# Router's first half inside the mixer block, expert 0 gathered on its own, three more expert slots loaded over mixer buffers

## The chip, the cores and the metric

One Trainium2 chip, and on it one core. The metric is the device time of one execution of the whole program in microseconds; each version was executed three times and the median is compared. All data are fp32.

## The reference, cut to what matters

A sequence of 256 tokens of width 1024 passes a mixer, then an expert layer with expert-choice routing, then two further layers. The change touches the end of the mixer and the start of the expert layer:

```python
def first_block(x, ...):
    ...
        x = x + _mixer(...)            # ends in  merged @ w_out
        x = x + _expert_choice_ffn(...)
...
def _expert_choice_ffn(x, norm_g, w_router, w_e_gate, w_e_up, w_e_down):
    xn = _rmsnorm(x, norm_g)
    aff = jax.nn.softmax((xn @ w_router).astype(jnp.float32), axis=-1)
    cap = CAPACITY_FACTOR * S // N_EXPERTS          # 32 tokens an expert, 16 experts
    gate, idx = lax.top_k(jnp.swapaxes(aff, 1, 2), cap)
    xg = xn[bidx, idx]
    h = (jax.nn.silu(jnp.einsum('becd,edf->becf', xg, w_e_gate))
         * jnp.einsum('becd,edf->becf', xg, w_e_up))
    yo = jnp.einsum('becf,efd->becd', h, w_e_down) * gate[..., None].astype(xg.dtype)
    return jnp.zeros((B, S, D), yo.dtype).at[bidx, idx].add(yo)
```

Each expert has three matrices of 1024 x 1536 or 1536 x 1024.

## The kernel before, in words

The program is a row of blocks, one for each stage: `mixer`, `experts`, `gmlp`, two `swiglu`, an attention and a last norm. In a block each engine has its own list of instructions, ordered by semaphores; a block ends when all engines have come to its end, and buffers of the block are given up with it. Tokens lie on the 128 partitions in T = 2 tiles.

**Mixer.** Its dense products run through a stream of weight granules (`Stream`): SyncE loads a granule into `mix_ring` (L138), ScalarE and VectorE split it into two fp32r parts (L147, L157), TensorE makes three products of each (L169 to L171). `steps` is one list that all engines follow: granules in order, the evacuation of a block of columns behind its last granule, and the small steps hung to a granule with `put`. The last granules are those of `w_out`, halves `out0` and `out1` in turns; `mturn` turns the merged branches (L880). L959 adds the branches into `merged`; the second time that this is done for the last branch, `merged_ready` is 2. L968 adds a half of the result to `x`.

**Weights of the experts.** An expert's weights are NS = 10 slots: 0 to 3 of the gate matrix, 4 to 7 of the up matrix, 8 and 9 of the down matrix, two halves of it, each twice as large (L1211). Slots 0 to 3 lie in `m.ring`, which the mixer's early buffers share, so for expert 0 SyncE loads slot 0 ahead of the mixer's last granule and 1 to 3 behind it. Slots 4 to 9 lie in `e_ring`, which is allocated in the `experts` block; SyncE issues them for expert 0 once the mixer block has ended, and a small table `late` behind the first of them. From then on there is one place for each slot: slot i of the next expert is issued when TensorE has counted `used` for slot i of this one (L1211 behind its wait).

**Router.** TensorE turns `x` (L224, in the helper `turn_tokens`); ScalarE and VectorE evacuate it with the gain as `xnT` (L1299, L1419); TensorE makes the logits (L1335). ScalarE sums the squares (L200), GpSimd makes `rstd` (L206, L208), ScalarE makes `xshi`, the high part of the normed tokens (L1303), VectorE `xslo`, the low part (L1423). Then the maximum (L1427, L1428), the exponential (L1306), the scaling (L1430, L1432), the transposes of the affinities (L1340), and behind them four products with the identity that put `x` into the PSUM accumulators (L1344). VectorE copies the turned affinities (L1435) and picks 32 tokens an expert: four rounds of an eight-fold maximum and a replacement (L1438, L1440), then eight operations that break ties and number the chosen tokens (L1442 to L1449). TensorE turns the numbers (L1347), VectorE makes the one-hot `hot` (L1454) and its product with the affinities `hotg` (L1458).

**Gather.** One-hot products fetch the tokens of all 16 experts at once, high and low part, fp32r, 32 matmuls of 512 columns (L1356), with token columns read at a stride of eight as weights; the results go to `xgT` and, for expert 0, to `xgs` (L1312 to L1313, L1463 to L1464).

**Loop over the experts.** TensorE turns the expert's gates (L1372), then the hidden part: gate and up products slot by slot, in four column groups of 32 (L1380), silu and product on ScalarE and VectorE (L1320, L1468), three transposes (L1386), their copy (L1470), the down products of slots 8 and 9 (L1395), their evacuation (L1322, L1472), and two times two products that add the result to the accumulators (L1365). GpSimd takes the next expert's tokens and gates (L1483, L1491).

## Time and profile before

| what | value |
|---|---|
| median of 3 executions | 1588.63 us (1588.58 to 1588.75) |
| the profiled execution | 1586.74 us |
| its span, first to last instruction | 1584.9 us |
| TensorE busy | 1325.2 us (84%) |
| VectorE busy | 516.7 us (33%) |
| ScalarE busy | 521.8 us (33%) |
| GpSimd busy | 222.5 us (14%) |
| mean granted TensorE clock | 0.935 |
| read from HBM | 445.10 MB, 282 GB/s over the span |

The busy shares are means over stages with different limits. The page's strip of 40 slices shows the DMA engines at nine tenths and 426 GB/s from the tenth slice to the twenty-fourth, which is the expert stage; the mixer before it and the layers behind it move far less. [...] Times of a timeline count from the span's start.

### The profile page before, as it was taken

Reading aid. Unit: us, or ns where it says so; the run is one execution under the profiler, and the core shown is the slowest. Engines: PE = TensorE matmul, PEld = TensorE weight load, DVE = VectorE, ACT = ScalarE, POOL = GpSimd, SP = SyncE. Lnnn points to the kernel's source line nnn. Section 1 sums busy time; section 2 is a strip of 40 time slices with the busy share of each in tenths; the row PEclk is TensorE's granted clock in tenths of the full one; section 3 lists DMA queues with packets and bytes.
Section 4 is the critical chain, followed back from the end, with each engine's and each line's share of the span. In section 5 each row is a group of like instructions: output and inputs, shape, how many; then the busy total and the mean of one; then the engine's idle time right before and its main releaser. Section 6 shows DMA issues by size and latency. Waiting matters only on the chain. (4 is left out here: it accounts for less than half of the span.)

```text
span 1584.9 us, 17985 instructions
## 1 busy us (share of the span) xinstructions
PE 1325.2 (84%) x7072; PEld 847.7 (53%) x7072; DVE 516.7 (33%) x881; ACT 521.8 (33%) x785; POOL 222.5 (14%) x133
## 2 busy tenths in 40 slices
PE   7999999687777666666666666999999999999998
PEld 7778888532222112222222111677888877778886
DVE  5887767500000000000000000463333436643333
ACT  6656653311110000111110100644434457554442
POOL 0010000000000000000000000473222162223221
PEclk9999999898877778899889999999999999999999
DMA  8664447799999999999999999754655554355650
GB/s 241 174 173 120 114 136 282 317 375 426 426 426 426 426 426 426 427 426 426 426 426 426 426 426 421 277 162 162 204 189 177 168 186 142 106 186 185 188 170 27
DMA packets 122778, 446.73 MB, mean 282 GB/s; under 512 B 8680, under 2 KB 61288, under 8 KB 98160
## 3 DMA queue, kind: packets, MB, share of 16 engines
q1 hardware_dynamic: 121104, 445.29, 73.7%
q10 hardware_dynamic: 1632, 0.88, 0.2%
q8 instruction: 26, 0.43, 0.1%
q14 instruction: 16, 0.13, 0.0%
HBM read 445.10 MB, written 1.05 MB: 282 GB/s over the span
## 5 line engine op out<-in xcount | busy, mean ns | idle before, releaser
L1395 PE MATMUL ps<-sb_e_ring,sb_hT 128*32 128x512 f32 x768 | 196.1, 673 | 60.6 <-DMA sb_e_ring<-w_e_down 59.7
L1380 PE MATMUL ps<-sb_e_ring,sb_consts 128*32 128x384 f32 x1024 | 114.2, 574 | 113.2 <-DMA sb_e_ring<-w_e_up 113.2
L169 PE MATMUL ps<-net_whi,sb_xhi 128*128 128x512 f32 x480 | 190.5, 397 | 4.3 <-DVE sb_xlo L242 3.3
L171 PE MATMUL ps<-net_whi,sb_xlo 128*128 128x512 f32 x480 | 187.6, 391 | 0.0
L170 PE MATMUL ps<-net_wlo,sb_xhi 128*128 128x512 f32 x480 | 187.3, 390 | 0.0
L1322 ACT ACTIVATE sb_xs<-ps 128x512 f32<-128x512 f32 x16 | 9.6, 597 | 458.1 <-PE ps L1395 458.1
L1395 PEld LDWEIGHTS ps<-sb_e_ring,sb_hT 128*32 128x32 f32 x768 | 49.4, 122 | 198.0 <-issue 182.0
L1764 ACT ACTIVATE net_whi<-sb_ring 128x2048 fp32r<-128x2048 f32 x64 | 122.4, 1915 | 64.0 <-PE ps L171 61.8
L1468 DVE TENSOR_TENSOR sb_sg<-ps,sb_sg 128x384 f32<-128x384 f32 x16 | 8.9, 557 | 386.3 <-PE ps L1380 386.3
L1380 PEld LDWEIGHTS ps<-sb_e_ring,sb_consts 128*32 128x32 f32 x1024 | 30.1, 120 | 192.2 <-DMA sb_e_ring<-w_e_up 158.0
L1777 POOL TENSOR_TENSOR net_wlo<-sb_ring,net_whi 128x2048 fp32r<-128x2048 f32 x20 | 92.2, 4609 | 215.4 <-ACT net_whi L1764 215.4
L1777 DVE TENSOR_TENSOR net_wlo<-sb_ring,net_whi 128x2048 fp32r<-128x2048 f32 x44 | 101.0, 2295 | 51.0 <-ACT net_whi L1764 51.0
L169 PE MATMUL ps<-mix_whi,sb_xhi 128*128 128x512 f32 (+2 forms) x272 | 108.6, 399 | 2.2 <-DVE mix_wlo L157 2.2
L1380 PE MATMUL ps<-sb_ring,sb_consts 128*32 128x384 f32 x1024 | 88.8, 489 | 22.0 <-DMA sb_ring<-w_e_gate 12.2
L157 DVE TENSOR_TENSOR mix_wlo<-sb_mix_ring,mix_whi 128x1024 fp32r<-128x1024 f32 (+2 forms) x82 | 94.4, 1164 | 37.2 <-ACT mix_whi L147 36.8
L171 PE MATMUL ps<-mix_whi,sb_xlo 128*128 128x512 f32 (+2 forms) x272 | 104.8, 385 | 0.0
L170 PE MATMUL ps<-mix_wlo,sb_xhi 128*128 128x512 f32 (+2 forms) x272 | 104.6, 385 | 0.0
L169 PEld LDWEIGHTS ps<-net_whi,sb_xhi 128*128 128x128 f32 x480 | 90.5, 189 | 24.0 <-DVE net_wlo L157 3.0
L171 PEld LDWEIGHTS ps<-net_whi,sb_xlo 128*128 128x128 f32 x480 | 90.4, 188 | 19.4
L170 PEld LDWEIGHTS ps<-net_wlo,sb_xhi 128*128 128x128 f32 x480 | 90.6, 189 | 18.0
L1483 POOL COPY sb_hotgs<-sb_xs 128x256 f32 (+1 forms) x16 | 6.4, 400 | 629.2 <-PE ps L1380 612.3
L1472 DVE COPY sb_xs<-ps 128x512 f32<-128x512 f32 x16 | 11.1, 691 | 248.0 <-PE ps L1395 248.0
(350 smaller groups left out, 1991.1 us busy)
## 6 DMA issues: line engine op xcount, KB each, us to landing
sb_ring<-w_e_gate SPq DMA_DIRECT2D x64, 1536.0 KB, 38.4
sb_e_ring<-w_e_up SPq DMA_DIRECT2D x64, 1536.0 KB, 38.9
sb_e_ring<-w_e_down SPq DMA_DIRECT2D x32, 3072.0 KB, 37.2
...
```

What stands on the lines that cost most here:

```text
L157: eng.tensor_tensor(self.lo[:, g % self.lo_bufs, 0:n], self.ring[:, g % self.slots, 0:n], self.hi[:, g % self.hi_bufs, 0:n].bitcast(F32), ...
L169: pe.matmul(out, hi, whi, start=start, stop=False)
L170: pe.matmul(out, hi, wlo, start=False, stop=False)
L171: return pe.matmul(out, lo, whi, start=False, stop=stop)
L1322: act.activation(ysb[:, 0:BANK], ps[:, DOWN[0], :], ACT.Copy).then_inc(y_act, 1)
L1380: mm = pe.matmul(ps[j * CAP:(j + 1) * CAP, GATE if i < 4 else UP, 0:FJ], xgs[:, k, :], place(i)[:, q * E_FF + j * FJ:q * E_FF + (j + 1) * FJ],
L1395: mm = pe.matmul(ps[j * CAP:(j + 1) * CAP, DOWN[h], :], hT[:, b, j * CAP:(j + 1) * CAP], place(i)[:, q, b * D + h * BANK:b * D + (h + 1) * ...
L1468: dve.tensor_tensor(hs[:, :], ps[:, UP, 0:FJ], sg[:, :], ALU.mult).then_inc(h_ready, 1)
L1472: dve.tensor_copy(ysb[:, BANK:], ps[:, DOWN[1], :]).then_inc(y_dve, 1)
L1483: pool.tensor_copy(hotgs[:, :, :, :], hotg[:, :, bass.ds(e, 1), :].to_broadcast([P, T, J, CAP])).then_inc(xgs_ready, 1)
L1764: act.activation(st.hi[:, g % st.hi_bufs, 0:n], st.ring[:, g % st.slots, 0:n], ACT.Copy).then_inc(st.hi_ready, 1)
L1777: eng.tensor_tensor(st.lo[:, g % st.hi_bufs, 0:n], st.ring[:, g % st.slots, 0:n], st.hi[:, g % st.hi_bufs, 0:n].bitcast(F32), ALU.subtract ...
```

## The change

In the mixer's block, eight transposes of x's first half stand behind the second-last `out1` granule, and behind the last one eight logit products of that half, eight transposes of the second half and its logits. `xnT` now lies in `xs`. The squares are summed by halves on ScalarE, GpSimd adds the two and makes `rstd`, all in the mixer block; a last Exp on ScalarE there is of a dummy value. Mixer buffers `conv`, `qkT`, `decay`, `amat`, `irow` (one slot) and `sel`, `u`, `gt` (two slots) move to a new `ring2`, and three more slots of expert 0, 4 to 6, are loaded over them from within the mixer block: slot 4 behind `yblo`, slots 5 and 6 behind `merged_ready`. `e_ring` holds slot 7 and the two down slots.

In the experts' block, `xshi`, `xslo` and the copy of the affinities are gone; the selection marks chosen tokens by a fourth replacement, and one comparison, one scan and one product take the place of eight operations. Expert 0's tokens are gathered first, by fp32 products of `x` itself with a one-hot of 32 columns that carries `rstd`, into one PSUM bank, and one VectorE product makes `xgs`. The other 15 experts are gathered by 16 fp32 products of 480 columns between expert 0's hidden part and its down part. In the loop the turned gates and their copy come behind the hidden part, and GpSimd takes the tokens ahead of the gates.

```diff
+        conv, qkT = late_room(P, 4, SEQ), late_room(P, 2, SEQ)
+        decay, amat = late_room(P, 6 * P), late_room(P, T, SEQ)
+        irow = late_room(2 * A_HEADS, SEQ)
+        assert used2[0] == SLOT
+        sel = late_room(8, 8, P)
+        u, gt = late_room(P, T, B_W), late_room(P, T, 2, D)
...
+        put("out1", 2, "xturn", 0)
+        put("out1", 3, "logits", 0)
+        put("out1", 3, "xturn", 1)
+        put("out1", 3, "logits", 1)
...
             for i in range(1, EARLY):
+                if i == RING:
+                    sp.wait_ge(yblo, 4)
+                elif i == RING + 1:
+                    sp.wait_ge(merged_ready, 2)
                 load_expert(sp, m, I, 0, i)
...
+                elif what == "xturn":
+                    for t in range(T):
+                        if v == 0:
+                            act.wait_ge(*evac_at["out0"][0])
+                        else:
+                            act.wait_ge(x1_ready, t + 1)
+                        act.activation(ps[:, zbanks(f"out{v}")[t], :], m.x[:, t, v * BANK:(v + 1) * BANK], ACT.Square,
+                                       accum_out=m.sumsq2[:, v, t:t + 1]).then_inc((x0_squared, m.sumsq_ready)[v], 1)
+                    for c in (4 * v, 4 * v + 1):
+                        act.wait_ge(m.xturn_ps, 4 + c // 2 + 1)
+                        act.activation(xnT[:, c, :], turned_ps(m, [SA, SB, SC, SD], c), ACT.Copy,
+                                       scale=col(m, "ffn")[:, c:c + 1]).then_inc(xnT_act, 1)
+                    if v == 1:
+                        act.activation(m.warm[:, :], m.half[:, 0:1], ACT.Exp)
...
+                elif what == "xturn":
+                    if v == 0:
+                        pe.wait_ge(*evac_at["out0"][0])
+                    else:
+                        pe.wait_ge(x1_ready, T)
+                    for b in (2 * v, 2 * v + 1):
+                        for cc in range(2):
+                            for t in range(T):
+                                c = 2 * b + cc
+                                mm = pe.transpose(ps[:, (SA, SB, SC, SD)[b], cc * SEQ + t * P:cc * SEQ + (t + 1) * P],
+                                                  m.x[:, t, c * P:(c + 1) * P], m.ident)
+                        mm.then_inc(m.xturn_ps, 1)
+                elif what == "logits":
+                    pe.wait_ge(m.wr_in, 16)
+                    pe.wait_ge(x0_squared, T)
+                    pe.wait_ge(xnT_act, 2 * v + 2)
+                    pe.wait_ge(xnT_dve, 2 * v + 2)
+                    for t in range(T):
+                        for c in range(4 * v, 4 * v + 4):
+                            mm = pe.matmul(ps[:, LOGIT, t * N_EXP:(t + 1) * N_EXP], xnT[:, c, t * P:(t + 1) * P], m.wr[:, c, :],
+                                           start=c == 0 and t == 0, stop=c == DC - 1 and t == T - 1)
+                    if v == 1:
+                        mm.then_inc(m.logits_ps, 1)
...
+                elif what == "xturn":
+                    for c in (4 * v + 2, 4 * v + 3):
+                        dve.wait_ge(m.xturn_ps, 4 + c // 2 + 1)
+                        dve.tensor_scalar(xnT[:, c, :], turned_ps(m, [SA, SB, SC, SD], c), col(m, "ffn")[:, c:c + 1], None,
+                                          ALU.mult).then_inc(xnT_dve, 1)
...
+            pool.wait_ge(m.sumsq_ready, 2 * T)
+            link(pool.tensor_tensor(m.sumsq[:, :], m.sumsq2[:, 0, :], m.sumsq2[:, 1, :], ALU.add))
+            norm_pool(pool, m, 1)
...
+SLOT = GK * E_FF
+RING, RING2 = 4, 3
+EARLY = RING + RING2
...
         def _(act):
...
-            act.wait_ge(m.rstd_ready, 2)
-            for t in range(T):
-                act.activation(xshi[:, t, :], m.x[:, t, :], ACT.Copy, scale=m.rstd[:, t:t + 1]).then_inc(xshi_ready, 1)
...
+            def hidden(e):
+                act.wait_ge(used, e * NS + 4)
+                act.activation(sg[:, :], ps[:, GATE, 0:FJ], ACT.Silu).then_inc(sg_ready, 1)
+            def out(e):
+                act.wait_ge(g_ps, e + 1)
+                act.activation(gs, ps[:, UP, 0:SEQ], ACT.Copy).then_inc(gs_ready, 1)
+                act.wait_ge(y0_ps, e + 1)
+                act.activation(ysb[:, 0:BANK], ps[:, DOWN[0], :], ACT.Copy).then_inc(y_act, 1)
+            hidden(0)
             for c in range(0, DC, 2):
                 act.wait_ge(gather_ps, c + 1)
-                act.activation(xgs[:, c, :], ps[:, 4 + c % 4, 0:CAP], ACT.Copy, scale=gain[:, c:c + 1])
-                act.activation(xgT[:, c, :], ps[:, 4 + c % 4, :], ACT.Copy, scale=gain[:, c:c + 1]).then_inc(xg_act, 1)
...
+                act.activation(xgT[:, c, CAP:], ps[:, DOWN[c % 2], CAP:], ACT.Copy, scale=gain[:, c:c + 1]).then_inc(xg_act, 1)
+            out(0)
+            with act.Fori(1, N_EXP) as e:
+                hidden(e)
+                out(e)
...
         def _(pe):
-            turn_tokens(pe, m, m.x, NBANKS)
-            pe.wait_ge(m.wr_in, 16)
-            for t in range(T):
-                for c in range(DC):
...
-                    mm = pe.matmul(ps[:, LOGIT, t * N_EXP:(t + 1) * N_EXP], xnT[:, c, t * P:(t + 1) * P], wr[:, c, :],
-                                   start=c == 0, stop=c == DC - 1)
-            mm.then_inc(logits_ps, 1)
             pe.wait_ge(aff_ready, T)
...
-            pe.wait_ge(slot_ready, 1)
+            pe.wait_ge(rank_ready, 1)
             for t in range(T):
-                mm = pe.transpose(ps[:, SLOT, t * N_EXP:(t + 1) * N_EXP], affT[:, t * P:(t + 1) * P], m.ident[0:N_EXP, 0:N_EXP])
-            mm.then_inc(slot_ps, 1)
-            pe.wait_ge(xslo_ready, T)
-            pe.wait_ge(hot_ready, T)
+                mm = pe.transpose(ps[:, RANK, t * N_EXP:(t + 1) * N_EXP], rank[:, t * P:(t + 1) * P], m.ident[0:N_EXP, 0:N_EXP])
+            mm.then_inc(rank_ps, 1)
+            pe.wait_ge(hot0_ready, 1)
             for c in range(DC):
-                if c >= 4:
...
                 for t in range(T):
-                    for part in (xshi, xslo):
-                        mm = pe.matmul(ps[:, 4 + c % 4, :], part[:, t, :].rearrange("p (q k) -> p k q", k=DC)[:, c, :],
-                                       hot[:, t, :, :].rearrange("p e c -> p (e c)"),
-                                       start=t == 0 and part is xshi, stop=t == T - 1 and part is xslo)
-                mm.then_inc(gather_ps, 1)
-            pe.wait_ge(xg_act, DC // 2)
-            pe.wait_ge(xg_dve, DC // 2)
+                    mm = pe.matmul(ps[:, FIRST, c * CAP:(c + 1) * CAP], by_rows(m.x[:, t, :])[:, c, :], hot0[:, t, :],
+                                   start=t == 0, stop=t == T - 1)
+            mm.then_inc(first_ps, 1)
...
+            def out(e):
                 pe.wait_ge(h_ready, e + 1)
                 for b in range(FB):
                     mm = pe.transpose(ps[:, GATE, b * P:(b + 1) * P], hs[:, :].rearrange("c (p b) -> c b p", b=FB)[:, b, :], m.ident)
                 mm.then_inc(hT_ps, 1)
+                pe.wait_ge(hotgs_ready, e + 1)
+                for t in range(T):
+                    mm = pe.transpose(ps[:, UP, t * P:(t + 1) * P], hotgs[:, t, :, :].rearrange("p j c -> p (j c)"), m.ident)
+                mm.then_inc(g_ps, 1)
...
+            hidden(0)
+            pe.wait_ge(hotr_ready, 1)
+            for c in range(DC):
+                if c >= 2:
+                    pe.wait_ge((xg_act, xg_dve)[c % 2], c // 2)
+                for t in range(T):
+                    mm = pe.matmul(ps[:, DOWN[c % 2], CAP:], by_rows(m.x[:, t, :])[:, c, :],
+                                   hotr[:, t, 1:, :].rearrange("p e c -> p (e c)"), start=t == 0, stop=t == T - 1)
+                mm.then_inc(gather_ps, 1)
+            pe.wait_ge(xg_act, DC // 2)
+            pe.wait_ge(xg_dve, DC // 2)
+            out(0)
+            with pe.Fori(1, N_EXP) as e:
+                hidden(e)
+                out(e)
...
-            gain = col(m, "ffn")
-            for c in BY_DVE:
-                dve.wait_ge(m.xturn_ps, 4 + c // 2 + 1)
-                dve.tensor_scalar(xnT[:, c, :], turned_ps(m, NBANKS, c), gain[:, c:c + 1], None, ALU.mult).then_inc(xnT_dve, 1)
             dve.wait_ge(m.rstd_ready, 2)
-            for t in range(T):
-                dve.wait_ge(xshi_ready, t + 1)
-                dve.scalar_tensor_tensor(xslo[:, t, :], m.x[:, t, :], m.rstd[:, t:t + 1], xshi[:, t, :].bitcast(F32),
-                                         ALU.mult, ALU.subtract).then_inc(xslo_ready, 1)
-
-            dve.wait_ge(logits_ps, 1)
...
-            src = affT
+            src = ps[0:N_EXP, AFF, 0:SEQ]
             for r in range(CAP // 8):
-                link(dve.max(top8[:, :], src[:, :]))
-                if r < CAP // 8 - 1:
-                    link(dve.match_replace(work[:, :], top8[:, :], src[:, :], -1.0))
-                    src = work
...
+                link(dve.max(top8[:, r, :], src))
+                link(dve.match_replace(work[:, :], top8[:, r, :], src, -1.0))
+                src = work[:, :]
+            link(dve.tensor_scalar(sel[:, :], work[:, :], -1.0, None, ALU.is_equal))
+            link(dve.tensor_tensor_scan(rank[:, :], one, sel[:, :], 0.0, ALU.mult, ALU.add))
+            dve.tensor_tensor(rank[:, :], rank[:, :], sel[:, :], ALU.mult).then_inc(rank_ready, 1)
+            dve.wait_ge(rank_ps, 1)
             dve.wait_ge(late_in, 16)
+            ranks = [ps[:, RANK, t * N_EXP:(t + 1) * N_EXP] for t in range(T)]
+            link(dve.tensor_copy(rank0[:, :], ps[:, RANK, 0:T * N_EXP].rearrange("p (t e) -> p e t", t=T)[:, 0, :]))
             for t in range(T):
...
+                ins = dve.tensor_scalar(hot0[:, t, :], late[:, :], rank0[:, t:t + 1], m.rstd[:, t:t + 1], ALU.is_equal, ALU.mult)
+            ins.then_inc(hot0_ready, 1)
             for t in range(T):
-                dve.tensor_tensor(hotg[:, t, :, :], hot[:, t, :, :].bitcast(F32), aff[:, t, :].unsqueeze(2).to_broadcast([P, N_EXP, CAP]),
+                ins = dve.tensor_tensor(hot[:, t, :, :], ranks[t].unsqueeze(2).to_broadcast([P, N_EXP, CAP]),
+                                        late[:, :].unsqueeze(1).to_broadcast([P, N_EXP, CAP]), ALU.is_equal)
+            link(ins)
+            dve.wait_ge(first_ps, 1)
+            dve.tensor_tensor(xgs[:, :, :], ps[:, FIRST, 0:DC * CAP].rearrange("p (k c) -> p k c", k=DC),
+                              gain.unsqueeze(2).to_broadcast([P, DC, CAP]), ALU.mult).then_inc(xgs_ready, 1)
+            for t in range(T):
+                ins = dve.tensor_scalar(hotr[:, t, :, :], hot[:, t, :, :], m.rstd[:, t:t + 1], None, ALU.mult)
+            ins.then_inc(hotr_ready, 1)
+            for t in range(T):
+                dve.tensor_tensor(hotg[:, t, :, :], hot[:, t, :, :], aff[:, t, :].unsqueeze(2).to_broadcast([P, N_EXP, CAP]),
                                   ALU.mult).then_inc(hotg_ready, 1)
...
+            def hidden(e):
...
+            hidden(0)
+            for c in range(1, DC, 2):
+                dve.wait_ge(gather_ps, c + 1)
+                dve.tensor_scalar(xgT[:, c, CAP:], ps[:, DOWN[c % 2], CAP:], gain[:, c:c + 1], None, ALU.mult).then_inc(xg_dve, 1)
+            out(0)
+            with dve.Fori(1, N_EXP) as e:
...
+            def take_next(e):
+                pool.wait_ge(used, e * NS + NGU)
+                pool.tensor_copy(xgs[:, :, :], xgT[:, :, bass.ds((e + 1) * CAP, CAP)]).then_inc(xgs_ready, 1)
+                pool.wait_ge(g_ps, e + 1)
+                take_hot(e + 1)
             pool.wait_ge(hotg_ready, T)
             take_hot(0)
+            pool.wait_ge(xg_act, DC // 2)
+            pool.wait_ge(xg_dve, DC // 2)
             with pool.Fori(0, N_EXP - 1) as e:
-                pool.wait_ge(used, e * NS + NGU)
-                take_hot(e + 1)
-                pool.tensor_copy(xgs[:, :, :], xgT[:, :, bass.ds((e + 1) * CAP, CAP)]).then_inc(xgs_ready, 1)
+                take_next(e)
...
+        with ExitStack() as first:
+            m.ring2 = first.enter_context(nc.sbuf_tensor("sb_ring2", [P, RING2 * SLOT], F32))
+            mixer(nc, m, I)
+            experts(nc, m, I, st)
```

## Rows read from the trace of the kernel before

**Rows 1.** Stretch table: busy us per engine (records), granted clock, DMA share, GB/s.

```profile
330.00:980.00 650.00, 445.80 (x2838) 136.33 (x2837) 27.65 (x46) 61.48 (x90) 10.47 (x29) 0.87 1.01 426
```

**Rows 2.** Stretch table, 10 us each, at the transition.

```profile
270.00:280.00 10.00, 10.00 (x46) 8.28 (x45) 4.30 (x5) 1.49 (x2) 0.00 (x0) 1.00 0.52 220
280.00:290.00 10.00, 8.35 (x58) 7.33 (x57) 3.04 (x6) 3.59 (x8) 0.00 (x0) 1.00 0.34 116
...
310.00:320.00 10.00, 8.09 (x48) 6.80 (x50) 3.64 (x8) 5.61 (x10) 0.00 (x0) 1.00 0.70 296
320.00:330.00 10.00, 9.32 (x118) 3.75 (x110) 0.56 (x1) 0.49 (x1) 0.68 (x2) 1.00 0.89 343
```

**Rows 3.** SyncE's timeline: start us, us, line, what is loaded, count.

```profile
285.67 0.33 SPq L1211 DMA_DIRECT2D sb_e_ring<-w_e_up  x1
...
320.28 4.18 SPq L1211 DMA_DIRECT2D sb_ring<-w_e_gate  x4
...
336.42 4.00 SPq L1211 DMA_DIRECT2D sb_e_ring<-w_e_down  x2
```

**Rows 4.** The page's DMA issues: KB each, us to landing.

```profile
sb_ring<-w_e_gate SPq DMA_DIRECT2D x64, 1536.0 KB, 38.4
...
sb_e_ring<-w_e_down SPq DMA_DIRECT2D x32, 3072.0 KB, 37.2
```

**Rows 5.** VectorE's timeline at the mixer's end: start us, us, [idle before <-releaser].

```profile
262.89 1.29 DVE L959 TENSOR_TENSOR sb_xs<-sb_xs,sb_u 128x512 f32<-128x512 f32 x2
...
284.10 1.29 DVE L968 TENSOR_TENSOR sb_x<-ps,sb_x 128x512 f32<-128x512 f32 x2 [4.15 <-PE ps L171]
```

**Rows 6.** TensorE's timeline, eight transposes between two granules.

```profile
266.69 1.04 PE L880 MATMUL ps<-sb_consts,sb_xs 128*128 128x128 f32 x8
```

**Rows 7.** Groups of weight loads, 286 to 317: busy us, mean ns | idle before.

```profile
L1335 PEld LDWEIGHTS ps<-sb_wr,sb_xgT 128*128 128x128 f32 x32 | 3.7, 192 | 0.0
...
L1356 PEld LDWEIGHTS ps<-sb_hot,sb_xshi 128*128 128x128 f32 x16 | 5.3, 331 | 1.8 <-issue 1.5
```

**Rows 8.** VectorE's timeline through the router.

```profile
286.82 1.75 DVE L1419 TENSOR_SCALAR sb_xgT<-ps,sb_cols 128x256 f32<-128x256 f32 x4 [1.43 <-PE ps L224]
...
294.92 0.18 DVE L1427 TENSOR_REDUCE sb_smx<-ps 128x2 f32<-128x32 f32 x1
...
297.43 0.41 DVE L1435 COPY sb_xs<-ps 16x256 f32<-16x256 f32 x1 [0.69 <-PE ps L1340]
297.88 0.42 DVE L1438 MAX8 sb_top<-sb_xs 16x8 f32<-16x256 f32 x1
...
298.84 0.42 DVE L1438 MAX8 sb_top<-sb_xs 16x8 f32<-16x256 f32 x1
...
303.94 0.68 DVE L1448 TENSOR_TENSOR_SCAN sb_xs<-sb_consts,sb_xs 16x256 f32<-16x256 f32 x1
...
305.45 1.29 DVE L1454 TENSOR_TENSOR sb_hot<-ps,sb_rows 128x512 fp32r<-128x512 f32 x2 [0.39 <-PE ps L1347]
```

**Rows 9.** TensorE's timeline: expert 0, and one slot of a later expert.

```profile
318.57 5.37 PE L1380 MATMUL ps<-sb_ring,sb_consts 128*32 128x384 f32 x64 [0.62 <-ACT sb_consts L1317]
...
329.78 0.61 PE L1386 MATMUL ps<-sb_consts,sb_sg 128*128 128x128 f32 x3 [0.68 <-DVE sb_sg L1468]
331.04 8.81 PE L1395 MATMUL ps<-sb_e_ring,sb_hT 128*32 128x512 f32 x48 [0.65 <-DVE sb_hT L1470]
...
390.84 2.79 PE L1380 MATMUL ps<-sb_e_ring,sb_consts 128*32 128x384 f32 x16 [2.03 <-DMA sb_e_ring<-w_e_up]
```

**Rows 10.** Timeline of weight loads, identity products of 512 columns.

```profile
300.12 0.19 PEld L1344 LDWEIGHTS ps<-sb_x,sb_consts 128*128 128x128 f32 x1 [0.24 <-issue]
300.55 0.19 PEld L1344 LDWEIGHTS ps<-sb_x,sb_consts 128*128 128x128 f32 x1 [0.24 <-issue]
```

**Rows 11.** Stretch table, 1 us each, around the clock's fall and rise.

```profile
292.00:293.00 1.00, 0.00 (x0) 0.00 (x0) 0.48 (x1) 1.00 (x2) 0.00 (x0) 0.90 0.96 407
...
299.00:300.00 1.00, 1.00 (x3) 0.42 (x2) 0.93 (x4) 0.00 (x0) 0.00 (x0) 0.69 0.98 418
```

139 lines of the change are left out of this document (52 added, 87 removed).

## The prediction

> **What bounds the kernel now.** I read first the stretch table from the end of the first half of the expert stage to its end: from 330 to 980 us the DMA engines are never idle and move 426 GB/s, while TensorE has work for 446 of 650 us [rows 1]. So an expert (8 slots of 1536 KB, 2 of 3072 KB [rows 4], 18.9 MB) costs 44.3 us of transfer whatever the engines do, a slot of 1536 KB costs 3.69 us, and only time in which nothing is transferred, at the transition from the mixer, can be won. Then I read that transition in stretches of 10 us [rows 2]. 270:280 moved 220 of 426 GB/s and 280:290 moved 116: the engines fell silent at 270 + 10 x 220/426 = 275.16 and were back at 290 - 10 x 116/426 = 287.28, a first gap of 12.1 us. By the same reading 310:320 and 320:330 give silence from 316.95 to 321.95, a second gap of 5.0 us. Together 17.1 us.
>
> The SyncE timeline says why [rows 3]. The remaining six slots of expert 0 are issued at 285.67, when the mixer block ends (its last addition ends at 284.10 + 1.29 = 285.39 [rows 5], 0.28 us earlier); data flow 1.61 us after the issue. And slot 0 of expert 1 goes at 320.28, when TensorE has used slot 0 of expert 0, 1.71 us after its first matmul at 318.57 [rows 9]; data flow 1.67 us after that. The first gap is thus set by the end of the block, the second by the router and the gather ahead of 318.57.
>
> **The change, part by part.** The sum is made on the profiled execution (span 1584.9 us, run 1586.74 us); the median of the runs shown is 1588.63, and I take the same difference off that.
>
> *Three slots early.* After the mixer's last granule SyncE now waits for yblo (long past) and for merged_ready at 2, which is the end of the last L959 addition, 262.89 + 1.29 = 264.18 [rows 5]. That is before 275.16, so slots 4 to 6 follow on without a gap and carry the transfers to 275.16 + 3 x 3.69 = 286.24. Nothing of the mixer is queued behind these waits: its last granule has been issued.
>
> *Block end.* What is added to the mixer's tail: eight transposes ahead of the last out1 granule cost TensorE 1.04 us [rows 6], so the last addition runs from 285.14 to 286.43. 16 logit records at the pace of their weight loads, 3.7/32 = 0.116 us [rows 7], run to 286.9 beside that addition; eight more transposes to 287.9; then ScalarE and VectorE each evacuate two 128x256 pieces at 1.75/4 = 0.44 us [rows 8] to 288.85; the second 16 records end at 290.7, the last result some 0.15 later. Squares (ScalarE, 286 to 287.4), the mean and power on GpSimd, and the Exp table load on ScalarE lie beside this. The transposes of x's first half, their squares and evacuations lie under the last granule; without that cover they would cost 1.04 + 0.9 us. Block end plus 0.28: SyncE issues slot 7 at 291.15, 5.5 us later than before, and data flow at 292.76. First gap: 292.76 - 286.24 = 6.5 us instead of 12.1. Slots 7 to 9 are 7.86 MB, 18.5 us: expert 0 is in at 311.2.
>
> *Router, second half.* In the trace of before it runs from the reduction at 294.92 to the first selection step at 297.43, 2.51 us [rows 8]; the copy there goes, the first maximum reads PSUM instead. Four rounds of maximum and replacement at 298.84 - 297.88 = 0.96 are 3.84 us; one comparison, about 0.4; scan and product 305.06 - 303.94 = 1.12 (the one-hot row at 305.45 waited 0.39 after the product); transposes 0.39 [rows 8]. That sum is 8.3 us where the same stretch took 10.5, and it starts at 291.15, right behind the block, because the xshi and xslo that stood between logits and reduction are gone: ranks at 299.4. Rank copy and two 128x32 one-hots are not in the trace; between 0.2 and the 1.29 of the two 128x512 ones, I take 0.6, near the small end since they have 1/16 of the elements: 300.0. The late table is issued behind slot 7 and must be in by 299.4; one slot's transfer from 292.76 leaves 2.9 us.
>
> *First gather.* 16 fp32 products, so 32 records by the pattern of the logits, with 128 weight columns read at a stride of eight. Lower bound: the logits' pace 0.116, 3.7 us. The strided weight loads of the gather of before took 331 ns where contiguous ones took 192 [rows 7]; I add that difference to the pace, 0.255 us, 8.2 us in all, and hold 0.34 each, 10.9 us, as the upper bound (no overlap at all). It ends at 308.2, one 128x256 product on VectorE makes xgs at 308.6. Slot 0 of expert 1 is issued 1.71 later, 310.3, and flows at 312.0: second gap 0.8 us instead of 5.0.
>
> [...]
>
> *Gather of the rest.* It now stands between expert 0's hidden part and its down part. 16 fp32 products of 480 columns are 32 records; at full clock such weights follow each other at 300.55 - 300.12 = 0.43 us for 512 columns [rows 10], so 0.403, 12.9 us. The stride is covered (0.33 under 0.40). Who waits: slots 8 and 9 of expert 1, which need the down part of expert 0. Hidden part 308.6 + 2 x 5.37 = 319.3; gather 332.2; last evacuation 333.1; transposes of h and their copy 331.04 - 329.78, about 1.3: 334.4 (the hotgs transposes hide under that copy); slot 8 is released 336.42 - 331.04 = 5.4 later [rows 3, 9], 339.8. Expert 1's first eight slots last from 312.0 to 341.5, and an issue is wanted 1.67 before that, at 339.8. That is on the edge: a third gap of 0.3 us, between 0 and 1.5.
>
> *No cost.* The loop from expert 1 on only reorders transposes and copies inside a stage that waits for DMA [rows 1]; without that cover the hotgs transposes would cost 0.4 us an expert. The fp32r halves vanish with the DVE and ACT work they needed. The end of the stage (last landing, down part, scatter) is unchanged.
>
> *Sum.* Before 12.1 + 5.0 = 17.1; after 6.5 + 0.8 + 0.3 = 7.6. Gain 9.5 us: span 1575.4, profiled run 1577.2, median 1588.63 - 9.5 = 1579.1 us.
>
> **The rivals.** [...]
>
> *The gather of the rest at half clock (the slower side).* 0.86 us per record, 25.6 us: slot 8 of expert 1 is released 12.7 us later, the third gap is 13.0, the total 20.3, and the time 1588.63 + 3.2 = 1591.8 us. It decides from a gather of 12.9 + 9.5 = 22.4 us. Against it: dense wide fp32 matmuls are what brought the clock back, and their weights then followed at 0.43 us [rows 10, 11].
>
> *The three slots don't go early* (a queue or the ring wait holds them to the block's end): first gap 292.76 - 275.16 = 17.6, then 29.5 us of transfer cover the router; total 17.6 and 1589.1 us.
>
> *A fast gather* (0.116 per record): second and third gap nothing, gain 10.6, and with the block ending 1 us sooner 11.6: 1577.0 to 1578.0 us.
>
> **How the numbers follow.** Forecast with the fast gather beside it 0.68 (1576.5 to 1581), low clock 0.17, early slots late 0.03, rest gather at half clock 0.08, something unnamed near no change 0.04. The range 1576.5 to 1585.0 takes in the first two. About 0.2% (3.2 us) is what can be told from no change; the low-clock case clears it four times in five. Faster 0.82, same 0.10, slower 0.08.
>
> **What the profile would show.** SyncE: loads of slots 4 to 6 issued by 265, slot 7 at about 291.2, expert 1's first at about 310.3, its first down slot at about 339.8. Stretches: silence of 6.5 us near 286 to 293, almost none after. The first gather's 32 records in about 8 us. The stage's last load, and everything behind it, 9.5 us earlier. The prediction is wrong if the gather of the rest takes over 16 us, if the clock is at half from 300 to 312, or if the mixer block ends after 293.

## The result, and the profile after

| | before | after |
|---|---|---|
| median of 4 executions each, on one chip | 1588.69 us (1588.58 to 1588.94) | 1572.42 us (1571.06 to 1574.91) |
| ratio, 95% interval | | 0.9899 [0.9882, 0.9916] |
| profiled execution | 1586.74 us | 1571.06 us |
| its span | 1584.9 us | 1569.2 us |

The gain is 16.3 us where 9.5 were forecast, and the time lies 4 us under the low end of the range. Run twice more beside the kernel before, on other occasions (a_again and after_beside below), the kernel after stood at 0.9894 and 0.9913, so 14 to 17 us is what it gains.

The stretch table of the kernel after: columns as in [rows 2], in the order PE (TensorE's matmul), PEld (its weight load), DVE (VectorE), ACT (ScalarE), POOL (GpSimd), then the granted TensorE clock as a share of the full one, the DMA share and GB/s. SPq in a timeline is SyncE's queue of DMA issues.

```profile
270.00:280.00 10.00, 10.00 (x46) 8.28 (x45) 4.00 (x5) 1.50 (x3) 0.00 (x0) 1.00 1.01 430
280.00:290.00 10.00, 8.94 (x64) 8.02 (x63) 3.04 (x6) 5.52 (x14) 1.09 (x3) 1.00 0.62 262
290.00:300.00 10.00, 6.99 (x17) 3.12 (x16) 6.94 (x24) 2.08 (x5) 0.00 (x0) 0.66 0.85 330
...
310.00:320.00 10.00, 10.00 (x121) 3.65 (x113) 0.00 (x0) 0.49 (x1) 0.40 (x1) 0.96 0.86 338
...
340.00:350.00 10.00, 10.00 (x64) 3.40 (x60) 0.69 (x1) 0.60 (x1) 0.00 (x0) 1.00 1.01 420
...
500.00:650.00 150.00, 103.63 (x679) 30.46 (x671) 5.42 (x9) 4.90 (x10) 2.40 (x6) 0.85 1.01 430
```

Two things are to be seen. The transition: with 430 as the full rate, 280:290 lacks 3.9 us of transfer and 290:300 lacks 2.3, a first gap of 6.2 us; 310:320 lacks 2.1, 340:350 lacks 0.2. Together 8.6 us, where [rows 2] gave 17.1: 8.5 us won. And the last column of the last line: the whole expert stage moves 430 GB/s, where [rows 1] had 426. Over the 600 us from 350 to 950 that is 600 x (1 - 426/430) = 5.6 us, and nothing in the prediction has it. The two are 14.1 of the 15.7 us between the spans; the other 1.6 us are not accounted for. 0.3 of them is an earlier mixer (expert 0's slot 0 is issued at 254.68 instead of 254.98); no experiment here was aimed at the rest.

SyncE's timeline of the kernel after, to be laid beside [rows 3]:

```profile
260.64 4.17 SPq L1285 DMA_DIRECT2D sb_ring<-w_e_up  x3
290.56 0.33 SPq L1285 DMA_DIRECT2D sb_e_ring<-w_e_up  x1
...
311.03 4.24 SPq L1285 DMA_DIRECT2D sb_ring<-w_e_gate  x4
...
340.57 4.00 SPq L1285 DMA_DIRECT2D sb_e_ring<-w_e_down  x2
```

The three early slots are issued by 264.8. Slot 7 goes at 290.56 (forecast 291.15), expert 1's first slot at 311.03 (310.3), its first down slot at 340.57 (339.8). TensorE between them, to be laid beside [rows 6, 9]:

```profile
284.52 1.85 PE L937 MATMUL ps<-sb_wr,sb_xs 128*128 128x16 f32 x16
286.22 1.07 PE L927 MATMUL ps<-sb_consts,sb_x 128*128 128x128 f32 x8
288.36 1.93 PE L937 MATMUL ps<-sb_wr,sb_xs 128*128 128x16 f32 x16 [1.06 <-DVE sb_xs L1202]
...
299.61 7.83 PE L1412 MATMUL ps<-sb_hot,sb_x 128*128 128x32 f32 x32 [0.80 <-DVE sb_hot L1511]
308.03 10.57 PE L1430 MATMUL ps<-sb_ring,sb_consts 128*32 128x384 f32 x112 [0.59 <-DVE sb_consts L1518]
...
319.82 13.27 PE L1469 MATMUL ps<-sb_hotr,sb_x 128*128 128x480 f32 x32
```

Logits in two halves, the first gather in 7.83 us (forecast 8.2) from 299.61 (300.0), the gather of the rest in 13.27 (12.9). Every time named here lies within a microsecond of its forecast; one step between them does not, the first expert's slot 0, which comes below under the second gap.

### The profile page after: what moved, and what is told of

It reads as the page before. It is cut to its first block and busy times, and to the rows that moved or that the text cites. A ratio compares the mean times of both kernels' runs of the same rounds, so it can differ in the third digit from the quotient of the medians.

```text
span 1569.2 us, 17990 instructions
## 1 busy us (share of the span) xinstructions
PE 1336.2 (85%) x7104; PEld 855.3 (55%) x7104; DVE 514.5 (33%) x876; ACT 478.6 (31%) x737; POOL 221.8 (14%) x134
## 5 line engine op out<-in xcount | busy, mean ns | idle before, releaser
L1430 PE MATMUL ps<-sb_ring,sb_consts 128*32 128x384 f32 x1792 | 176.9, 534 | 99.2 <-DMA sb_ring<-w_e_up 77.2
L1451 PE MATMUL ps<-sb_e_ring,sb_hT 128*32 128x512 f32 x768 | 192.1, 679 | 54.0 <-DMA sb_e_ring<-w_e_down 53.1
L1430 PEld LDWEIGHTS ps<-sb_ring,sb_consts 128*32 128x32 f32 x1792 | 53.3, 115 | 220.6 <-DMA sb_ring<-w_e_up 112.2
L1559 POOL COPY sb_consts<-sb_xgT 128x256 f32 x15 | 6.0, 400 | 580.7 <-PE ps L1430 556.8
L147 ACT ACTIVATE mix_whi<-sb_mix_ring 128x1024 fp32r<-128x1024 f32 (+2 forms) x82 | 80.7, 1021 | 18.7 <-PE ps L171 16.0
L1380 ACT ACTIVATE sb_consts<-ps 128x256 f32<-128x256 f32 x16 | 6.1, 383 | 234.6 <-PE ps L1442 234.6
```

Of the source, the lines that this page charges most:

```text
L147: act.activation(self.hi[:, g % self.hi_bufs, 0:n], self.ring[:, g % self.slots, 0:n], ACT.Copy).then_inc(self.hi_ready, 1)
L1380: act.activation(gs, ps[:, UP, 0:SEQ], ACT.Copy).then_inc(gs_ready, 1)
L1430: mm = pe.matmul(ps[j * CAP:(j + 1) * CAP, GATE if i < 4 else UP, 0:FJ], xgs[:, k, :], place(i)[:, q * E_FF + j * FJ:q * E_FF + (j + 1) * FJ],
L1451: mm = pe.matmul(ps[j * CAP:(j + 1) * CAP, DOWN[h], :], hT[:, b, j * CAP:(j + 1) * CAP], place(i)[:, q, b * D + h * BANK:b * D + (h + 1) * ...
```

## The experiments

Where the extra 5.6 us come from was open, so the first question was which part of the change the rate goes with. Three theories stood at first: L, the layout of the large buffers (the ring in two parts); P, the phase in which the 16 DMA engines happen to run; T, ScalarE's table loads, of which the loop of before has two an expert and the loop of after none. A and O came after the first four runs: A, the address of the buffers in SBUF; O, the order of the loop on the engines. Differences are between medians, ratios are to the kernel before on the same chip.

**a_again**, the kernel after, unchanged, on the chip of the next three experiments.

> The changed kernel itself, once more. In its first profile the expert stage moved 430 GB/s where the kernel before moved 426, which over 15 experts (283 MB) is 5.6 us that no step of the prediction held, and its four times spread over 3.9 us where those of before spread over 0.4. Theory P (phase): the rate of the stage takes one of a few levels, by how the 16 DMA engines fall in step after the transition; it can differ from execution to execution, so times spread over 1571 to 1576 us and this profile shows 430 or another level between 426 and 430. Theory L (layout: the new places of the slots make the rate) and theory T (the two activation table loads per expert that are gone from the loop made it slower before): 430 GB/s again, and the spread is of some other origin.

Measured 1571.27 us, 0.9894 [0.9878, 0.9911], 430 GB/s. The rate is a property of the program, not of a day. The mixer block ended 1 us later here (slot 7 at 291.60) and the third gap was 1.1 us instead of 0.2: the silences are good to about a microsecond from one execution to the next. Read as above, the three gaps sum to 10.2 us here and to 8.6 in the first profile, and that is most of the 2.1 us between the two profiled executions.

**router_only**: the router's half in the mixer block and expert 0 gathered alone, without the early slots.

```diff
-            for i in range(1, EARLY):
-                if i == RING:
-                    sp.wait_ge(yblo, 4)
-                elif i == RING + 1:
-                    sp.wait_ge(merged_ready, 2)
+            for i in range(1, RING):
...
-            for i in range(EARLY, NS):
+            for i in range(RING, NS):
```

> The changed kernel, but slots 4 to 6 of expert 0 are issued after the mixer block, as slots 7 to 9; same layout, same router, same gathers. Silence of the DMA engines: from 275 to about 292.3 (17.2 us), then 29.3 us of transfers cover the router and both gathers, so no second and third gap: 17.2 us in all, what the kernel before has. Theory L or T: stage at 430 GB/s, so 5.6 us faster than before, ratio 0.9965 (1583.1 us). Theory P: ratio between 0.9965 and 1.000 depending on the level that this timing falls into.

Measured 1580.31 us, 0.9952 [0.9935, 0.9968]. Its stretches:

```profile
270.00:280.00 10.00, 10.00 (x46) 8.28 (x45) 4.01 (x5) 1.50 (x3) 0.00 (x0) 1.00 0.49 208
280.00:290.00 10.00, 8.94 (x64) 8.03 (x63) 3.04 (x6) 5.53 (x14) 1.09 (x3) 1.00 0.01 2
```

270:280 lacks 5.2 us, 280:290 lacks 10.0, and 290:300 (325 GB/s) lacks 2.4: 17.6 us of silence, then none, exactly the silence of the rival in which the three slots don't go early, and half a microsecond more than before. Still it is 7.7 us faster than before, where 5 to 6 were expected from the rate alone; its stage moves 430 GB/s. The remaining 2 us are not explained.

**early_only**: the kernel before with the ring in two parts, the mixer's buffers regrouped as in the change, and slots 4 to 6 early.

```diff
+                if i == RING:
+                    sp.wait_ge(yblo, 4)
+                elif i == RING + 1:
+                    sp.wait_ge(merged_ready, 2)
...
-        m.ring = sb("ring", [P, EARLY * GK * E_FF])
+        m.ring = sb("ring", [P, RING * GK * E_FF])
...
+            m.ring2 = first.enter_context(nc.sbuf_tensor("sb_ring2", [P, RING2 * SLOT_W], F32))
```

> The kernel before with the new layout and the three more early slots alone; router, gather and loop are those of before. Silence: 286.1 to 287.3 (1.2 us), expert 0 is in at 305.8, expert 1 starts at 321.9 as before: 16.1 us; 17.3 in all, as before. Theory L: stage at 430 GB/s, 1583 us, ratio 0.9965. Theory T: 426 GB/s, 1588.8 us, ratio 1.000. Theory P: either, or between.

Measured 1587.78 us, 0.9997 [0.9988, 1.0007], 426 GB/s. L falls. The first gap shrank and the second took it: 310:320 moved nothing here, since expert 1's first issue still came at 321.84 and what used to be in flight until 317 was already in. Three slots early are worth nothing by themselves.

**kick_before**: SyncE's loop in five parts, with a transfer of 1028 bytes to one partition ahead of the later four.

```diff
+                if n:
+                    sp.dma_start(kick[:, :], I["c_consts"][0:1, 0:257]).then_inc(kicked, 16)
```

> The kernel before, with SyncE's loop over the experts cut into five loops of three experts and, between them, one transfer of 1028 bytes to one partition, which only one of the 16 DMA engines carries (four such in all; nothing reads it). It delays one engine against the others by a small part of a microsecond. Theory P: the rate changes between the five parts of the stage within one trace, between levels from 426 to 430 GB/s, and stays at its level in between. Theories L and T: 426 GB/s in all five parts, 1588.7 us.

Measured 1587.98 us, 1.0001 [0.9991, 1.0011], 426 to 427 GB/s in every part. Each of the four transfers is one packet of 1028 bytes in the trace and takes 48 ns. P gets no support.

**before_noload** takes the table loads out of the loop of before, **after_load** puts two into the loop of after.

```diff
+            act.activation(sg[:, 0:1], m.half[:, 0:1], ACT.Silu)
             with act.Fori(0, N_EXP) as e:
```

> The kernel before with one ScalarE instruction more, a SiLU of one column written to sg just ahead of the loop over the experts. The two activation table loads (1.28 us each) that the loop of the kernel before runs through for each expert then stand once ahead of the loop and not in it. Theory T (each table load takes 1.28 us of ScalarE and fetches through the same DMA engines, so that 16 experts with two loads each bring the transfer rate of the expert stage from 430 to 426 GB/s): the windows of the stage show 430 GB/s, the period of an expert goes from 44.25 to 43.87 us, and the time falls by 14.7 x 0.38 = 5.6 us to 1582.5 us. Rival A (the place of the small tiles in SBUF shifts the ring against something) and rival O (the order of the loop on GpSimd or TensorE): 426 GB/s and 1588 us.

```diff
                 act.activation(ysb[:, 0:BANK], ps[:, DOWN[0], :], ACT.Copy).then_inc(y_act, 1)
+                act.activation(m.warm[:, :], m.half[:, 0:1], ACT.Exp)
```

> The kernel after with one ScalarE instruction more at the end of each expert, an exponential of one column, which makes ScalarE load its table twice for each expert, as the kernel before does. Theory T: 426 GB/s in the expert stage and 5.6 us more, 1577 us. Rivals A and O: 430 GB/s and 1571.5 us, since 2.56 us more of ScalarE an expert lie beside the transfers.

One stretch of before_noload, then the same of after_load:

```profile
500.00:650.00 150.00, 104.06 (x671) 32.18 (x667) 6.11 (x10) 5.64 (x15) 2.23 (x6) 0.89 1.01 426
```

```profile
500.00:650.00 150.00, 103.94 (x671) 31.37 (x673) 5.42 (x9) 13.21 (x19) 2.40 (x6) 0.84 1.01 430
```

The fourth pair of numbers is ScalarE: 5.64 us busy without the loads, 13.21 with them, and the rate is 426 without and 430 with. T falls on both sides. Nor does the trace show a transfer that goes with a load: apart from the 12288-byte packets of the weights, the 500 us from 400 to 900 hold 1792 packets of 4 bytes in the kernel before, whose loop has the loads, and 1792 in before_noload. Times: 1588.25 us, 1.0003 [0.9993, 1.0013], and 1573.97 us, 0.9919 [0.9902, 0.9935].

**pad_before**: the kernel before with two unused tiles of 16 and 4 bytes a partition where the kernel after has `sumsq2` and `warm`.

```diff
+        m.pad2, m.pad1 = sb("pad2", [P, 2, T]), sb("pad1", [P, 1])
         m.ring = sb("ring", [P, EARLY * GK * E_FF])
```

> The kernel before with two small unused tiles (16 and 4 bytes a partition) allocated where the kernel after has its own new small tiles, so that what is allocated behind them lies at other addresses of SBUF. Rival A (addresses): 430 GB/s in the expert stage and 1582.5 us. Theory T and rival O: 426 GB/s, 1588 us.

```profile
500.00:650.00 150.00, 107.25 (x671) 32.62 (x667) 6.11 (x10) 16.39 (x24) 2.23 (x6) 0.86 1.01 430
```

430 GB/s, 1582.30 us, 0.9967 [0.9954, 0.9981]: two unused tiles, twenty bytes together, are worth 5.3 us. By the addresses in the built programs, each of the two tiles takes a place of 32 bytes, so that everything behind lies 64 bytes higher. The ring starts at byte 39616 of a partition in the kernel before, 192 past a multiple of 256, and at 39680 = 155 x 256 here and in the kernel after. A slot is 12288 = 48 x 256 bytes of a partition, so all slots stand to 256 as the first does, and the expert ring (88768 before, 88832 here, 125696 after) stands as the ring.

**after_shift**, **pad_behind** and **pad_192** test that. The first puts 64 unused bytes ahead of the ring of after (39744), the second puts them in before behind the rings, the third puts 192 ahead of the ring of before (39808, a multiple of 128 but not of 256).

```diff
+        m.pad = sb("pad", [P, 16])
         m.ring = sb("ring", [P, RING * SLOT])
```

> The kernel after with one unused tile of 64 bytes a partition ahead of the ring, so that every tile from the ring on lies 64 bytes higher: the ring starts at byte 39744 of each partition (64 past a multiple of 128, as in the kernel before, whose ring starts at 39616) instead of 39680 (a multiple of 128). Theory A (the rate of the expert weights' transfers hangs on whether their place in SBUF is a multiple of 128 bytes): 426 GB/s in the expert stage and 5.6 us more, 1577 us. If the rate came from the loop's code after all: 430 GB/s and 1571.5 us.

```diff
         m.e_ring = sb("e_ring", [P, DOWN_AT + J * FB * D])
+        m.pad = sb("pad", [P, 16])
```

> The kernel before with one unused tile of 64 bytes behind the ring and the expert ring, so that only what the expert block allocates behind them (xgT, hot, xshi, hT and others) lies higher. Theory A, which is about the buffers that the transfers write: 426 GB/s and 1588 us. If it were the place of the tiles that the engines read: 430 GB/s and 1582.5 us.

```diff
+        m.pad = sb("pad", [P, 48])
         m.ring = sb("ring", [P, EARLY * GK * E_FF])
```

> The kernel before with one unused tile of 192 bytes a partition ahead of the ring: the ring starts at byte 39808, a multiple of 128 but not of 256. If multiples of 128 bytes are what counts: 430 GB/s in the expert stage and 1582.5 us. If it has to be a multiple of 256: 426 GB/s and 1588 us.

The same stretch of after_shift, then of pad_192:

```profile
500.00:650.00 150.00, 98.83 (x667) 30.47 (x665) 5.42 (x9) 4.91 (x10) 2.40 (x6) 0.89 1.01 426
```

```profile
500.00:650.00 150.00, 102.54 (x665) 32.24 (x661) 6.11 (x10) 15.90 (x23) 2.23 (x6) 0.93 1.01 426
```

after_shift 1580.64 us, 0.9956 [0.9941, 0.9971]; pad_behind 1587.90 us, 1.0003 [0.9993, 1.0013], 426 GB/s; pad_192 1588.12 us, 0.9998 [0.9988, 1.0008]. The whole change with a ring off the multiple of 256 has the rate of before, so O, the order of the loop, falls too; the place of the tiles behind the rings doesn't matter; a multiple of 128 doesn't do. TensorE reads the rings at the same addresses that the transfers write, and no run separates the two; but in the steady stage the transfers never wait for it (DMA share 1.01). after_shift lost 7 to 9 us instead of 5.6; its executions scatter more (1577.97 to 1581.63) and the profiled one, a span of 1576.1 us, lost 4 to 7. A part of the rest is seen in that trace: its gaps sum to about 10.7 us where the kernel after had 8.6.

**after_256** puts 256 unused bytes ahead of the ring (39936); **part_shift** puts ring and ring2 64 bytes off and leaves the expert ring on a multiple.

```diff
+        m.pad = sb("pad", [P, 64])
         m.ring = sb("ring", [P, RING * SLOT])
```

> The kernel after with 256 unused bytes a partition ahead of the ring: it starts at byte 39936, a multiple of 512 as well as of 256. If multiples of 256 bytes are what counts, as 39680 against 39616, 39744 and 39808 says: 430 GB/s in the expert stage, 1571.5 us. If 39680 is good for another reason: 426 GB/s and 1577 us.

```diff
+        m.pad = sb("pad", [P, 16])
         m.ring = sb("ring", [P, RING * SLOT])
...
+            m.pad2 = first.enter_context(nc.sbuf_tensor("sb_pad2", [P, 48], F32))
```

> The kernel after with the first seven slots of the rotation (ring and ring2) 64 bytes past a multiple of 256 and the last three (the expert ring, 43% of the bytes) on a multiple of it. If the place of each written buffer decides over its own transfers alone: 10.75 of 18.87 MB of an expert at the lower rate, so 428 GB/s in the expert stage and 1571.5 + 0.57 x 5.6 = 1574.7 us. If it is one buffer that decides: 426 or 430 GB/s, and 1577 or 1571.5 us.

```profile
500.00:650.00 150.00, 99.45 (x670) 30.71 (x668) 5.42 (x9) 4.91 (x10) 2.42 (x6) 0.90 1.01 429
...
607.00:634.00 27.00, 19.13 (x92) 6.11 (x93) 1.81 (x3) 0.98 (x2) 0.81 (x2) 0.87 1.01 431
635.00:649.00 14.00, 8.73 (x88) 2.62 (x84) 0.00 (x0) 0.49 (x1) 0.00 (x0) 0.85 1.01 426
```

after_256: 430 GB/s, 1574.02 us from two executions, 0.9914 [0.9894, 0.9934]. part_shift: the lines above, 429 GB/s, between the two levels though nearer the upper one than forecast; 1575.91 us, 0.9929 [0.9913, 0.9946]. So neither buffer decides for all. The distance between the issues of slot 0 of successive experts tells it finer than 1 GB/s: 44.27 us in before and after_shift, 43.88 in pad_before and the kernel after, 44.01 in part_shift. That is a third of the difference for the 57% of the bytes that lie off the multiple, and the last two lines show where it is: within one expert's 44 us the rate is down for about 15 us only, up to the last of the seven shifted slots, though these take 25 us.

The trace's records of the single packets, 12288 bytes each, say the same. In the kernel after and in pad_before a packet takes 460 ns through the whole steady stage. In the kernel before it takes 463.9 ns on average, but 460.3 ns from 328 to 338 us, and the longer packets set in only some 17 to 19 us after the transfers came back, at the first gap as at the second. So an address off the multiple does not slow each transfer by itself: it lets the rate fall once transfers have run for 11 to 19 us, counted from a silence or, in part_shift, from the end of the aligned slots. Why it takes that long is open, and P, a matter of phase, is not excluded as a part of it; what is shown is that no ring on a multiple of 256 falls.

**early_aligned**: early_only with the ring at 39680.

```diff
+        m.pad = sb("pad", [P, 16])
         m.ring = sb("ring", [P, RING * GK * E_FF])
```

> The kernel before with the three slots early and nothing else of the change, and with 64 unused bytes ahead of the ring, which puts it at 39680. Theory: the early slots alone fill the first silence with the transfers that hid the router, so they bring nothing, and the 64 bytes bring 430 GB/s: 1588 - 5.6 = 1582.4 us, with silences of about 17 us in all. If early slots bring something once the rate is higher: under 1580 us.

Measured 1582.05 us, 0.9961 [0.9947, 0.9976], 430 GB/s: pad_before's time with three slots early. In 310:320 it, too, moved 0 GB/s.

**gather_ahead**: the kernel after with the gather of the rest ahead of expert 0's hidden part on all engines.

```diff
-            hidden(0)
             pe.wait_ge(hotr_ready, 1)
             for c in range(DC):
...
             pe.wait_ge(xg_dve, DC // 2)
+            hidden(0)
             out(0)
```

> The kernel after with the gather of the other fifteen experts' tokens put ahead of expert 0's hidden part on all engines instead of inside expert 0. The first three slots of expert 0 then come free later by the 13.3 us of that gather, so that silence of the DMA engines of 2.1 us in front of expert 1's first issue becomes about 15 us, while the third silence (0.3 us in front of expert 1's down slots) goes. If the place of the gather is worth what the steps of the prediction say: 1571.3 + 13 = 1584 us, expert 1's first slots issued at 324 instead of 311. If the gap is filled or paid anyway elsewhere: under 1578 us. The rate of the expert stage should stay at 430 GB/s under theory T, since the loop has no table loads.

TensorE, a stretch and SyncE of gather_ahead:

```profile
308.90 16.06 PE L1468 MATMUL ps<-sb_hotr,sb_x 128*128 128x480 f32 x32 [1.38 <-DVE sb_hotr L1521]
```

```profile
310.00:320.00 10.00, 10.00 (x21) 6.07 (x20) 1.48 (x3) 1.32 (x2) 0.40 (x1) 0.76 0.03 11
320.00:330.00 10.00, 9.14 (x65) 5.48 (x67) 1.44 (x2) 2.60 (x3) 0.00 (x0) 1.00 0.16 39
```

```profile
327.52 4.18 SPq L1285 DMA_DIRECT2D sb_ring<-w_e_gate  x4
```

1588.05 us, 1.0005 [0.9995, 1.0015]: 14 to 17 us more than the kernel after, the whole gain, and 4 us more than expected. Expert 1's first slot is issued 16.5 us later than at 311.03, and the two stretches lack 9.7 + 9.1 = 18.8 us where the kernel after lacked 2.1. The gather took 16.06 us, 2.8 of them more than at the full clock, because it began at the low one (0.50 until about 315, 0.76 over 310:320). Inside expert 0 the same 32 matmuls took 13.27 us and cost 0.2 us of silence: there they lie beside the transfers of expert 1, here ahead of their issue.

**wide_first**: the first gather with its one-hots padded to 64 columns, against the low clock.

```diff
-        rank0, hot0 = sb("rank0", [P, T]), sb("hot0", [P, T, CAP])
+        rank0, hot0 = sb("rank0", [P, T]), sb("hot0", [P, T, 2 * CAP])
...
+            dve.memset(hot0[:, :, CAP:], 0.0)
```

> The kernel after with expert 0's one-hots twice as wide (32 columns of zeros behind the 32 that count), so that each of the 32 matmuls of the first gather moves 64 columns instead of 32 while its weight load sets the pace. Theory G (TensorE's granted clock of 0.50 from about 304 on comes from a gather in which the array has little to do; the load pace of 0.245 us hides the wider matmul): the gather still takes about 8 us, the clock stays at 1.00 through it, and expert 0's first slot takes about 1.5 us instead of 3.0, so expert 1's first issue comes 1.5 us earlier, the second silence shrinks from 2.1 to 0.6 us, and the time is 1570 us. Rival: the wider matmuls do not hold the clock and cost their own time where it is low: expert 1's issue at the same time or up to 2 us later, 1571.3 to 1573.5 us.

The kernel after, then wide_first, 2 us each; the third number from the end is the granted clock:

```profile
302.00:304.00 2.00, 2.00 (x10) 2.00 (x10) 0.00 (x0) 0.00 (x0) 0.00 (x0) 0.99 1.03 436
304.00:306.00 2.00, 2.00 (x10) 2.00 (x9) 0.00 (x0) 0.00 (x0) 0.00 (x0) 0.50 1.01 430
...
308.00:310.00 2.00, 1.97 (x16) 0.65 (x20) 1.96 (x4) 0.00 (x0) 0.00 (x0) 0.50 1.02 436
```

```profile
302.00:304.00 2.00, 2.00 (x10) 2.00 (x9) 0.81 (x2) 0.00 (x0) 0.00 (x0) 0.80 1.03 442
304.00:306.00 2.00, 2.00 (x10) 2.00 (x10) 0.00 (x0) 0.00 (x0) 0.00 (x0) 0.50 1.01 430
```

1574.28 us, 0.9914 [0.9900, 0.9927]. What theory G expected of 64 columns did not come: the granted clock went to 0.50 all the same. That doesn't settle what lowered it. Here the fall came about 1.5 us after the gather's start at 301.67, in the kernel after some 4 us after its start at 299.61, and in packed_beside, at nearly twice the pace, at about 303.4 as well; so what stood ahead of the gather may have a part. The gather took 7.92 us against 7.83: at a pace of 0.245 us, which the weight loads of 334 and 336 ns set (packed_x, below), neither the second 32 columns nor the halved clock show.

**packed_x**: ScalarE copies x so that the 128 columns of each stationary operand stand side by side; the first gather reads the copy.

```diff
+            for t in range(T):
+                ins = act.activation(xc[:, t, :, :], by_rows(m.x[:, t, :]), ACT.Copy)
+            ins.then_inc(xc_ready, 1)
...
-                    mm = pe.matmul(ps[:, FIRST, c * CAP:(c + 1) * CAP], by_rows(m.x[:, t, :])[:, c, :], hot0[:, t, :],
+                    mm = pe.matmul(ps[:, FIRST, c * CAP:(c + 1) * CAP], xc[:, t, c, :], hot0[:, t, :],
```

> The kernel after with a copy of x that has the 128 columns of each stationary operand side by side (two ScalarE copies of 1024 columns behind the exponentials, beside VectorE's selection rounds), read by the first gather in place of x itself, whose columns stand at a stride of eight. Theory S (the stride makes the weight load take 0.334 us and sets the gather's pace of 0.245 us a matmul; this is what made the step of the prediction right): the 32 matmuls take 32 x 0.116 = 3.7 us instead of 7.8, expert 1's first issue comes about 4 us earlier than in the kernel after, at 307, the second silence of 2.1 us goes, and the time falls by these 2.1 us, and by no more since the transfers then bound, to 1569 us. Rival (128 weight columns cost the same however they lie, and the pace is that of a gather with 32 columns): no change, 1571.5 us.

Measured 1572.21 us, 0.9901 [0.9885, 0.9918]. The gather took 4.8 us where 3.7 were expected, and the time did not stand apart from the kernel after's 1571.27 and 1572.42. Both then ran side by side on one chip:

> The kernel after once more, for a comparison with packed_beside on one chip. 1571 to 1573 us; expert 1's first issue at 311 to 312, a second silence of about 2 us.

> The same kernel as packed_x. Its trace had the first gather at 4.8 us instead of 7.8 and a second silence of 0.9 us, but its time (1572.2) did not stand apart from the kernel after's (1571.3 and 1572.4 in other calls). If the second silence is worth its time: 1 to 2 us under after_beside, about 1570 us. If what is won there is paid at the third silence or elsewhere: the same time as after_beside.

The gather's group of weight loads in the kernel after, then the same group and SyncE's issue in packed_beside:

```profile
L1412 PEld LDWEIGHTS ps<-sb_hot,sb_x 128*128 128x128 f32 x32 | 7.7, 334 | 0.9 <-DVE sb_hot L1511 0.9
```

```profile
L1418 PEld LDWEIGHTS ps<-sb_hot,sb_xc 128*128 128x128 f32 x32 | 4.1, 212 | 1.0 <-issue 1.0
...
308.20 5.39 SPq L1285 DMA_DIRECT2D sb_ring<-w_e_gate  x4
```

after_beside 1573.93 us (1573.19 to 1574.80), 0.9913 [0.9899, 0.9926]; packed_beside 1570.60 us (1569.52 to 1572.66), 0.9895 [0.9880, 0.9910]. Side by side 3.3 us faster, over all runs about 1 (1572.2 and 1570.6 against 1571.3, 1572.4 and 1573.9). It has the lowest median here, by an amount near what can be told; by the ratio to the kernel before, a_again stands as low (0.9894). The same 128 columns load in 212 instead of 334 ns, expert 1's first issue comes 4.2 us before after_beside's (312.41), and the second gap (340 GB/s in 310:320, 2.1 us) is down to 0.2 (422 GB/s). More than these 1.9 us the faster gather can't give, for the transfers bound again; what else is in the 3.3 is scatter or not known.

## Why the prediction was wrong, and where it was right

*The step that failed* is the premise of the prediction's first paragraph, on which "No cost" rests: it took 426 GB/s for the whole expert stage as something that the change doesn't touch, "44.3 us of transfer whatever the engines do". The change did touch it, down to 43.9 us, in a place that the prediction never looked at: two small tiles allocated ahead of the ring moved the ring onto a multiple of 256 bytes. Every kernel here with all rings on such a multiple moved 430 GB/s (the loop of before or of after, with table loads or without, early slots or not), every one with all of them 64, 128 or 192 bytes past it moved 426. pad_before prices it alone: 5.3 us. The forecast less that is 1573.8 us, 1.4 from the measured 1572.42 and inside its scatter. This part of the gain was luck: nobody placed the ring, and a change with small tiles of other sizes could as well have moved it off a multiple.

What is measured is 0.9% (426 against 430) with the ring 64, 128 or 192 bytes past the multiple alike, and nothing in the first 11 to 19 us (packets of 460.3 ns). That the address is the cause is shown; how it acts on the transfers is not.

*First gap.* Forecast 6.5 us, measured 6.2 and 7.0 (a_again). The early slots and the lengthening of the block came as worked out.

*Router.* The first gather started at 299.61 instead of 300.0. The rank copy and the one-hots, bounded between 0.2 and 1.29 us, took 0.70 (299.05 + 0.51 - 298.86) where 0.6 was chosen:

```profile
298.86 0.16 DVE L1509 COPY sb_rank<-ps 128x2 f32<-128x2 f32 x1 [0.44 <-PE ps L1407]
299.05 0.51 DVE L1511 TENSOR_SCALAR sb_hot<-sb_rows,sb_rank,sb_rstd 128x32 f32<-128x32 f32 x2
```

*First gather.* 8.2 us forecast, 7.83 measured, 0.245 us a record where 0.255 were taken. The fast gather (0.116 a record) falls. packed_x and packed_beside show that the layout of the 128 columns is what costs: the load takes 334 ns with the columns 32 bytes apart and 212 to 235 ns with them side by side. Even then a record takes 0.132 to 0.149 us and not 0.116.

*Second gap.* 0.8 forecast, 2.1 measured. This is half of the case of a low clock in the first gather, which had 0.17 of the chance: with loads that hide nothing (0.34 each, 10.9 us) and 2.79 us for expert 0's first slot, as at 390.84 in [rows 9], instead of a quarter of 5.37, it makes a second gap of 0.8 + 2.7 + 1.4 = 4.9 us, and with 6.5 and 0.9 for the other two a time of 1583.8 us, which the range takes in. The granted clock did fall to 0.50 at 304, though wide matmuls (L1404, 512 columns) had run until 298.6, 1 us before the gather, which was the argument against this case. The gather did not take the 10.9 us, for its loads set the pace at either clock, but the first slot took 3.00 us (311.03 - 308.03) instead of the forecast's 1.71. The case had the right cause and one of its two terms.

*Third gap.* 0.3 forecast, 0.2, 1.1 and 0.3 measured in three executions; "between 0 and 1.5" holds. The 0.3 was a choice, for the terms as written release slot 8 at 339.8 and want it at 339.8. The rival with the gather of the rest at half clock has a slip: 32 records at 0.86 us are 27.5 us and not 25.6, which belongs to 0.80. gather_ahead shows that its bound was the right thing to watch: out of its cover the gather costs 14 us and more.

*Sum of the gaps.* 9.5 us forecast, 8.5 measured, and 6.9 in a_again. With the rate held equal the change is worth 1582.30 - 1572.42 = 9.9 us at 430 GB/s (8.4 to 11.0 with the kernel after's other medians, on other chips) and 1588.32 - 1580.64 = 7.7 us at 426. So the mechanism was sized rightly to within 2 us, and a second, unrelated one lay on top.

*The parts are not additive.* At 430 GB/s early slots alone bring 0.3 us (early_aligned against pad_before), the router's part alone brings 2.0 (router_only against pad_before), both bring 9.9. The first two are differences across chips and not clear of the scatter, but the traces say the same: 18.2 us of silence in pad_before, 17.7 in early_aligned, 17.6 in router_only and 8.6 in the kernel after. The early slots only move silence from ahead of the router to behind it; the shorter path from block end to expert 1's first issue only pays once the transfers are far enough ahead to need it. The prediction's rival in which the slots don't go early forecast the silence of the second case to a tenth (17.6 us), and named the dependence one way; it did not cost the early slots without the router.
